# Norms by token columns, summed squares on VectorE, first loads by halves of the features

### Which function is being tuned?

```python
def rms_norm(x, g=None):
    xf = x.astype(jnp.float32)
    y = xf * lax.rsqrt(jnp.mean(xf * xf, axis=-1, keepdims=True) + EPS)
    ...

def modulate(x, g, shift, scale):
    return rms_norm(x, g) * (1 + scale) + shift

# in each of two layers, also for ctx with csh, csc (not for the last norm)
mod = (silu(c) @ ada_w[layer] + ada_b[layer])     # sh1, sc1, g1, sh2, sc2, g2
x = x + g1 * mixer(modulate(x, norm1_g[layer], sh1, sc1))
x = x + g2 * conv_ffn(modulate(x, norm2_g[layer], sh2, sc2), ...)
```

### What does the change do?

- Tile order at the start: modulation tiles 2 and 0, the first weight tile, tiles 3 and 1, then the other weights. The first norm and the first product run over features 0 to 511 first; the modulation of the rest is computed between the feature slices of that product.
- ScalarE still squares. VectorE adds the squares of slices 0 to 6 into one tile (`sum_square`). TensorE sums this tile and the last square over the partitions into one column per 128 tokens (`sum_tokens`), so that root and reciprocal are of 128x4 (128x2 at the last norm).
- VectorE multiplies the identity by each column, and matmuls of ones by these diagonals spread the result over all partitions in PSUM, where the scaling reads it (`spread_tokens`).
- A tiny root ahead of time loads ScalarE's table. Filler matmuls of 128x384, whose result isn't used, stand before each norm's first product (`warm`).

```diff
-    MPLACE = [SL_C, SL_B, SL_B + 1, SL_H] + [SL_C] * 20
+    MPLACE = [SL_B, SL_C, SL_B + 1, 2] + [SL_C] * 20
+    MCOPY = {0: 1, 1: 1, 2: 0, 3: 0}
+    MPREV = {3: 2, 1: 0, 4: 3, 5: 1}
...
+    dg0 = [sum(NT[i] // P for i in range(q)) for q in range(5)]
+    sqacc = [(zb[1] if q == 2 else wk[3][:, 0:512])[:, 0:NT[q]] for q in range(4)]
+    rdg = wk[2][:, 0:512]
...
-        def square(q, k):
-            e.wait_ge(s_sq, KC * q + k + 1)
-            ins = e.matmul(bank(("sq", q))[:, 0:NT[q]], onesd[:, :], part[k % 2][:, 0:NT[q]], start=k == 0,
-                           stop=k == KC - 1, skip_group_check=True)
-            ins.then_inc(s_squsd if k < KC - 1 else fullsem(("sq", q)))
-            if k == KC - 1:
-                held.discard(full["sq", q][0])
+        def warm(pt, n):
+
+            for _ in range(n):
+                e.matmul(pt[:, 0:384], ident, konst[:, 0:384], start=True, stop=True)
+
+        def sum_tokens(q):
+
+            pt = take(e, ("ss", q))
+            e.wait_ge(s_sqsum, 6 * q + 6)
+            e.wait_ge(s_sq, KC * q + KC)
+            for t in range(NT[q] // P):
+                e.matmul(pt[:, t:t + 1], sqacc[q][:, P * t:P * t + P], onesd[:, 0:1], start=True, stop=False)
+                ins = e.matmul(pt[:, t:t + 1], part[1][:, P * t:P * t + P], onesd[:, 0:1], start=False, stop=True)
+            ins.then_inc(fullsem(("ss", q)))
+
+        def spread_tokens(q, n):
+
+            pt = take(e, ("rr", q), hold=True)
+            warm(pt, n)
+            for t in range(NT[q] // P):
+                e.wait_ge(s_rdiag, dg0[q] + t + 1)
+                ins = e.matmul(pt[:, P * t:P * t + P], ones[:, :], rdg[:, P * t:P * t + P], start=True, stop=True)
+            ins.then_inc(fullsem(("rr", q)))
...
+        def abreast(names, T, ws, ready, pair_=None, q=None, n=0):
+
+            pts = [take(e, name, hold=q == 0) for name in names]
+            warm(pts[0], n)
             for k in range(KC):
                 ready(k)
                 r = hpart(k, 0, T) if pair_ is None else half(pair_, slice(None), k)
@@ -457,27 +481,37 @@
                     ins = mm3(e, pt[:, 0:T], half(w, slice(None), k, slice(P * c, P * c + P)), r, k == 0, k == KC - 1)
                     if k == KC - 1:
                         ins.then_inc(fullsem(name))
+            if q is not None:
+                held.discard(full["rr", q][0])
+                if q == 0:
+                    for name in names:
+                        held.discard(full[name][0])
...
-        take(e, ("sq", 0), hold=True)
-        for k in range(KC):
-            square(0, k)
+        sum_tokens(0)
+        spread_tokens(0, 0)
         e.wait_ge(s_s2, 1)
+        e.wait_ge(s_konst, 16)
+        mod_rows(2)
+        mod_fold(2)
         mod_rows(0)
-        mod_rows(1)
-        e.wait_ge(s_konst, 16)
         mod_fold(0)
-        mod_rows(2)
-        mod_fold(1)
-        mod_rows(3)
-        mod_fold(2)
-        mod_fold(3)
-
-
-        e.wait_ge(s_wlo, cum[1])
-        abreast([("f", c) for c in range(4)], 512, [(wpair(0), c) for c in range(4)],
-                lambda k: e.wait_ge(s_hlo, hz0[0] + 2 * k + 2))
+
+
+        def first_rows(k):
+            if k == 2:
+                mod_rows(3)
+            if k == 3:
+                mod_fold(3)
+            if k == 4:
+                mod_rows(1)
+                mod_fold(1)
+            e.wait_ge(s_wlo, k // 2 + 1)
+            e.wait_ge(s_hlo, hz0[0] + 2 * k + 2)
+
+        e.wait_ge(s_raw[0], landed[0])
+        abreast([("f", c) for c in range(4)], 512, [(wpair(0), c) for c in range(4)], first_rows, q=0, n=2)
...
-                if i or c:
-                    square(1, 4 * i + c - 1)
             wlast[3 + i] = filled(("eo", 4 * i + 3))
-        square(1, KC - 1)
         mod_rows(10)
+        sum_tokens(1)
         mod_fold(10)
+        spread_tokens(1, 0)
...
+                    abreast(names, T, [(wpair(t, v), c) for c in range(2) for v in range(2)], ready_h, q=q, n=3)
...
+        sum_tokens(3)
+        spread_tokens(3, 2)
...
+            if m % 12 in (2, 3, 8, 9):
+                n, h = m % 12 // 6, m % 2
+                g = col(("n1", "n2")[n], 8 * l + 4 * h, 4).unsqueeze(2).to_broadcast([P, 4, 2])
+                o = amuls[l][:, 16 * n + 8 * h:16 * n + 8 * h + 8].rearrange("p (c v) -> p c v", v=2)
                 e.wait_ge(*emptied(("fold", m)))
-                amul_at[l, n] = mark(e.scalar_tensor_tensor(o, m3[:, 24 * n + 8:24 * n + 16, :], 1.0, g, ADD, MULT))
+                amul_at[l, n, h] = mark(e.scalar_tensor_tensor(o, m3[:, c0:c0 + 4, :], 1.0, g, ADD, MULT))
...
+        def sum_square(q, k):
+            e.wait_ge(s_sq, KC * q + k + 1)
+            if k > 1:
+                e.wait_ge(s_sqsum, 6 * q + k - 1)
+            e.tensor_tensor(sqacc[q], sqacc[q], part[k % 2][:, 0:NT[q]], ADD).then_inc(s_sqsum, 1)
+
+        def norm(q, between):
 
             l, n, T = q // 2, q % 2, NT[q]
-            r = wk[2][:, 0:T]
-            e.wait_ge(*emptied(("sq", q)))
-            at = mark(e.reciprocal(r, r))
+            nt = T // P
+            e.wait_ge(*emptied(("ss", q)))
+            at = mark(e.reciprocal(nrm[:, 4:4 + nt], nrm[:, 0:nt]))
+            e.wait_ge(*at)
+            for t in range(nt):
+                e.tensor_scalar(rdg[:, P * t:P * t + P], ident, nrm[:, 4 + t:5 + t], None, MULT).then_inc(s_rdiag, 1)
             if q == 0:
-                mod_tail()
-            e.wait_ge(*at)
-            e.wait_ge(*amul_at[l, n])
+                mod_add(2)
+                mod_add(0)
 
             def scale(k):
                 h = wk[(0, 1, 3)[k % 3]]
+                if k == 0:
+                    e.wait_ge(*filled(("rr", q)))
+                if k % 4 == 0:
+                    e.wait_ge(*amul_at[l, n, k // 4])
                 if k >= 3:
                     e.wait_ge(s_hlo, hz0[q] + (T // L) * (k - 2))
                 for i in range(T // L):
                     hs = slice(L * i, L * i + L)
                     e.scalar_tensor_tensor(h[:, hs], xT[:, k, hs], amuls[l][:, 16 * n + 2 * k + i:16 * n + 2 * k + i + 1],
-                                           r[:, hs], MULT, MULT).then_inc(s_hz, 1)
+                                           bank(("rr", q))[:, hs], MULT, MULT).then_inc(s_hz, 1)
 
             scale(0)
             for k in range(KC):
-                if k + 1 < KC:
+                early = k + 1 < KC and (q, k) != (0, 3)
+                if early:
                     scale(k + 1)
                 h = wk[(0, 1, 3)[k % 3]]
                 for i in range(T // L):
@@ -1144,6 +1184,11 @@
                     e.wait_ge(s_hhi, hz0[q] + (T // L) * k + i + 1)
                     e.scalar_tensor_tensor(hs_[1][:, k, hs], h[:, hs], modcol(l, 3 * n, k, i),
                                            hs_[0][:, k, hs].bitcast(F32), ADD, SUB).then_inc(s_hlo, 1)
+                between(k)
+                if k + 1 < KC and not early:
+                    scale(k + 1)
+            e.wait_ge(s_hz, hz0[q + 1])
+            e.tensor_copy(nrm[:, 9:10], nrm[:, 4:5]).then_inc(freesem(("rr", q)), 1)
 
         def gated_add(name, c, l, part_, T):
             e.wait_ge(*filled(name))
@@ -1153,17 +1198,18 @@
             ins.then_inc(freesem(name), 1)
 
 
-        def mod_tail():
-            e.wait_ge(s_cols, 16)
-            mod_copy(1)
-            mod_add(0)
-            mod_add(1)
-            mod_copy(3)
-            mod_add(2)
-            mod_add(3)
-            lo(0)
-
-        norm(0)
+        def first_parts(k):
+            if 1 <= k <= 4:
+                lo(0, k - 1, k)
+            if k == 3:
+                mod_add(3)
+                mod_add(1)
+
+        e.wait_ge(s_cols, 16)
+        e.wait_ge(s_konst, 16)
+        for k in range(1, KC - 1):
+            sum_square(0, k)
+        norm(0, first_parts)
...
+                if i or c >= 2:
+                    sum_square(1, 4 * i + c - 1)
                 gated_add(("eo", 4 * i + c), 4 * i + c, 0, 2, 512)
...
-            if k >= 2:
-                e.wait_ge(s_squsd, 7 * q + k - 1)
-            e.activation(part[k % 2][:, 0:NT[q]], xT[:, k, 0:NT[q]], ACT.Square).then_inc(s_sq, 1)
+            if k == 0 and q == 2:
+                e.wait_ge(*filled(("fold", 15)))
+            if k >= 3:
+                e.wait_ge(s_sqsum, 6 * q + k - 2)
+            e.activation(part[k % 2][:, 0:NT[q]] if k else sqacc[q], xT[:, k, 0:NT[q]], ACT.Square).then_inc(s_sq, 1)
 
         def root(q):
-            e.wait_ge(*filled(("sq", q)))
-            e.activation(wk[2][:, 0:NT[q]], bank(("sq", q))[:, 0:NT[q]], ACT.Sqrt,
-                         bias=epsc[:, 0:1]).then_inc(freesem(("sq", q)), 1)
-
-        def shift(q):
+            e.wait_ge(*filled(("ss", q)))
+            e.activation(nrm[:, 0:NT[q] // P], bank(("ss", q))[:, 0:NT[q] // P], ACT.Sqrt,
+                         bias=epsc[:, 0:1]).then_inc(freesem(("ss", q)), 1)
+
+        def shift(q, k0=0, k1=KC):
...
+        e.activation(nrm[:, 8:9], epsc[:, 0:1], ACT.Sqrt)
```

(118 more changed lines are left out.)

5 lines of the change are left out of this document (removed).

### What does the profiler show before the change?

How to read it: one execution, slowest core, us unless ns; L and a number is a source line. 1 busy time by engine, 2 the same in 40 slices (tenths; PEclk the granted TensorE clock), 3 DMA queues, 4 the chain that set the end, 5 groups by cost and what they waited for, 6 DMA issues and landing times.

```text
span 2252.2 us, 27159 instructions
## 1 busy us (share of the span) xinstructions
PE 2095.5 (93%) x11544; PEld 1395.0 (62%) x11544; DVE 840.4 (37%) x1522; ACT 585.4 (26%) x997; POOL 71.7 (3%) x119
## 2 busy tenths in 40 slices
PE   6988999999899988999999989999899989999997
PEld 3766888878677568999988954333334334434332
DVE  4353634352386455765446631111111121111112
ACT  3222423242243455644446411000000000000001
POOL 0000000000000230000032000000000000000000
PEclk8999999999999999999999999999999999999999
DMA  9543334332422464546441888999999999999996
GB/s 364 187 150 111 107 119 144 106 115 85 158 85 84 153 210 145 179 154 199 169 150 57 323 351 373 422 428 427 428 427 427 427 428 428 427 427 427 428 416 282
DMA packets 163330, 592.87 MB, mean 263 GB/s; under 512 B 9058, under 2 KB 82786, under 8 KB 137732
## 3 DMA queue, kind: packets, MB, share of 16 engines
q1 hardware_dynamic: 161540, 589.68, 66.3%
q10 hardware_dynamic: 1664, 1.39, 0.2%
HBM read 590.00 MB, written 1.05 MB: 262 GB/s over the span
## 4 chain that ended last, share of the span: by engine, by line
PE 76%; DMA 14%; DVE 5%; ACT 3%; issue 1%; SPq 1%; ACTq 0%; DVEq 0%
PE ps L959 22%; PE ps L285 14%; PE ps L287 14%; PE ps L286 14%; DMA ring<-in_w_up_dram 10%; PE ps L906 3%; DMA ring<-in_ada_w_dram 3%; PE ps L925 2%; DVE wr L1093 2%; PE ps L419 2%; ACT big L2030 1%; DMA ring<-in_w_down_dram 1%; DMA ring<-in_even_w_in_dram 1%; SPq L2170 1%; PE ps L433 1%
## 5 line engine op out<-in xcount | busy, mean ns | idle before, releaser
L959 PE MATMUL ps<-ring,big 128*64 128x512 f32 x3024 | 683.1, 606 | 58.5 <-DMA ring<-in_w_up_dram 38.7
L959 PEld LDWEIGHTS ps<-ring,big 128*64 128x64 f32 x3024 | 246.7, 139 | 470.5 <-issue 461.2
L285 PE MATMUL ps<-h_hi,wr 128*128 128x512 f32 (+1 forms) x960 | 340.7, 355 | 29.6 <-DVE h_lo L1145 25.3
L1093 DVE TENSOR_TENSOR wr<-ring,wr 128x1024 fp32r<-128x1024 f32 (+1 forms) x248 | 285.8, 1211 | 136.9 <-ACT wr L1743 136.8
L286 PE MATMUL ps<-h_lo,wr 128*128 128x512 f32 (+1 forms) x960 | 332.7, 347 | 0.0
L287 PE MATMUL ps<-h_hi,wr 128*128 128x512 f32 (+1 forms) x960 | 332.4, 346 | 0.0
L1743 ACT CAST wr<-ring 128x1024 fp32r<-128x1024 f32 (+1 forms) x248 | 238.7, 1033 | 125.6 <-PE ps L287 101.6
L285 PEld LDWEIGHTS ps<-h_hi,wr 128*128 128x128 f32 x960 | 184.6, 192 | 61.5 <-issue 34.9
L286 PEld LDWEIGHTS ps<-h_lo,wr 128*128 128x128 f32 x960 | 184.7, 192 | 23.7 <-issue 2.9
L287 PEld LDWEIGHTS ps<-h_hi,wr 128*128 128x128 f32 x960 | 184.4, 192 | 22.0
L2030 ACT ACTIVATE big<-ps,s 128x128 f32<-128x128 f32 x64 | 24.0, 456 | 359.2 <-PE ps L906 359.2
(11 more groups left out here) (320 smaller groups left out, 2614.3 us busy)
## 6 DMA issues: line engine op xcount, KB each, us to landing
ring<-in_w_gate_dram SPq DMA_DIRECT2D x62, 2048.0 KB, 22.1
ring<-in_w_up_dram SPq DMA_DIRECT2D x59, 2048.0 KB, 18.5
ring<-in_w_down_dram SPq DMA_DIRECT2D x58, 2048.0 KB, 22.1
ring<-in_ada_w_dram SPq DMA_DIRECT2D x24, 2048.0 KB, 10.8
ring<-in_ffn_w_up_dram SPq DMA_DIRECT2D x44, 1024.0 KB, 7.6
ring<-in_ffn_w_down_dram SPq DMA_DIRECT2D x16, 1408.0 KB, 6.1
ring<-in_w_in_dram SPq DMA_DIRECT2D x9, 2048.0 KB, 8.0
ring<-in_odd_w_qkv_dram SPq DMA_DIRECT2D x6, 2048.0 KB, 8.2
```

The costliest lines, as they stand in the source:

```text
L285: e.matmul(o, l[0], r[0], start=first, stop=False)
L959: ins = e.matmul(pts[hf][HALF[z], :], lhs[:, k, HALF[z]], wt, start=k == 0, stop=False, skip_group_check=True)
L1093: e.tensor_tensor(wr[:, x], ring[:, x], h.bitcast(F32), SUB).then_inc(s_wlo, 1)
```

### What were the times without the change?

| | before |
|---|---|
| median of 3 runs | 2254.89 us (2252.93 to 2259.2) |
| profiled execution, its own time | 2254.24 us |
| its span in the profile | 2252.2 us |
| busy: TensorE / VectorE / ScalarE | 93% / 37% / 26% |
| chain that ended last: PE / DMA / DVE / ACT | 76% / 14% / 5% / 3% |
| granted TensorE clock, 0 to 30 / 30 to 46.4 / 46.4 to 70.2 us | 0.94 / 0.60 / 0.92 |
| granted TensorE clock, 212 to 222 / 222 to 240 us | 0.94 / 0.85 |
| DMA share, 0 to 46 / 300 to 600 / 1400 to 2252 us | 0.99 / 0.35 / 0.98 |

### What was predicted before the run?

TensorE limits around the first block's norms, idle during each chain. Start 7.5, second norm 4.5 + 6 + 1, third 5.5 + 6, last 1.5 + 2.5 + 4.5 + 1, together 40 us, less 3: 2218 us, range 2207 to 2236.

### Faster or slower?

New time over old: 0.9871, so faster.

| | before | after |
|---|---|---|
| median | 2257.05 us (4 runs, 2252.93 to 2261.45) | 2227.84 us (4 runs, 2226.17 to 2231.08) |
| profiled execution, its own time / span | 2254.24 / 2252.2 us | 2231.08 / 2229.0 us |
| PE / DVE / ACT busy | 2095.5 / 840.4 / 585.4 us | 2085.7 / 846.1 / 585.3 us |

The ratio is 0.9871 with a 95% interval of 0.9855 to 0.9888: 29 us, or 1.3%, less. The two profiled spans differ by 23.2 us, because the profiled execution of before is among its quicker ones and that of after is the slowest of its four. What follows is read from the traces and so explains these 23 us; the other 6 us lie in the spread of single executions.

The account below looks back on a forecast made before the run.

Parts of the forecast that it names:

- the parts of the sum: Whole kernel: start 7.5 us, second norm 4.5 + 6 + 1, third 5.5 + 6, last 1.5 + 2.5 + 4.5 + 1, together 40.
- the 3 us taken off: Whole kernel: 3 us deducted from the summed 40 us gain for new waits, giving 2218 us.
- the squares' matmuls leaving TensorE: At the norms: ones-matmuls leave TensorE, some 6 us at second and third each, about 2.5 at the last.
- the start term: First stage: weight tile moved up, half the products start near 30 instead of 46.45, stage ends about 7.5 us earlier.
- The second and third norm: Second: chain 4.5, squares 6, fillers 1 us; third: chain with table load moved ahead 5.5, squares 6 us.
- The last norm: Before the last norm's products: chain 1.5 us, squares' matmuls 2.5, TensorE's waits for squares 4.5, fillers 1.
- The fillers: Before the norms' first products: keep the clock up, about 1 us at two norms, nothing at the third.
- The shift lasted to the end: After the first block: later loads are released by buffers, so the time gained lasts to the end.
- The strongest way to slower: Norm stages: VectorE's sums delay weight splits about 4 us each, TensorE held up as much again; 2263 us, slower 0.02.
- Its other half: Slower case: fillers and the gap between feature halves hold up TensorE by as much again as the about 4 us.

### Why was the prediction right?

The forecast was 2218 us, range 2207 to 2236, and 2227.84 us was measured against 2257.05 before. Direction and main mechanism held; the gain was 29 us where 37 had been forecast from the 2254.89 us then known, and one term of the sum, the start, came out with the wrong sign. On the traces the parts of the sum, 40 us together, came to 23.8: 7.5 forecast at the start were 2.1 lost, 11.5 at the second norm were 9.2, 11.5 at the third 10.0, 9.5 at the last 6.9. All missed to the same side, and the time lies in the range because of its width and the 3 us taken off, not because each part was right.

**The main cause, the squares' matmuls leaving TensorE, was read rightly.** Before the change each norm had eight matmuls of ones over the squares, seven of them between products of an engine that was busy there all the time, each standing 0.87 us in its way at 512 tokens, about 6 us per norm. Before the last norm the in-order TensorE also waited 3.58 us for a square whose input VectorE delivered only after a weight split of 5.5 us. With nothing but the sums put back on TensorE, the kernel took 2252.12 us (ratio 0.9971), so about 24 of the 29 us were gone; in its profiled execution, the slowest of ten, the second block began 1.0 us earlier than before the change instead of 23.8. With VectorE's sums alone in the old kernel it took 2241.95 us (ratio 0.9932), and the second block began 14.6 us earlier. So the sums are needed for most of the gain, and are half and more of it by themselves. The two numbers need not add up to one whole, as the rest of the change is worth less without them: with all eight squares summed in columns TensorE lost another 5.3 us at the start. VectorE's sums fell into its idle time as forecast: it was busy 5.7 us more in all. The one wait of TensorE for a weight split that grew, from 0.98 to 2.72 us in the third norm's stage, lies behind the norm, where VectorE has no squares to add.

**The failed step is the start term, "half of the products can start near 30 instead of 46.45 ... the stage ends about 7.5 us earlier".** It rested on loading the first weight tile two places earlier and running the first product over half of the features first. The first product started at 36.47 instead of 46.45, and the stage ended 2.1 us later than before. The forecast took the loads as the only limit. They had come in time (with a wide root TensorE waited for the weight tile only until 27.5, as forecast), but what follows them was slower in two ways. TensorE came to the first modulation tile at 22.11, behind column sums and spreading that took from 15.67 to 22.1, with pairs of column matmuls 0.43 us apart where it is 0.22 at the second norm; VectorE had the second tile's columns at 31.2. With a wide root and reciprocal TensorE took up the tile at 19.30, and the first product started at 32.52, 3.95 us earlier. Even that is 5.0 us behind the landing of the weights, for their split, the scaling, the shift and the low part, where the forecast had left 2.7. In the middle, the tile for the second feature half was asked of TensorE only at 52.23, and its way over copy, columns, scaling, shift and low part left a hole until 58.76; after it the first dozen matmuls ran at a granted clock of 0.52 (58.4 to 64 us). The stage ended at 72.15 before the change, at 72.10 with VectorE's sums alone, at 68.60 with the order by halves and wide root and reciprocal, at 74.24 with the whole change, and at 74.55 with the old order and the narrow root. So the order by halves is worth 3.5 us with a wide root and next to nothing with the narrow one, and the narrow chain cost the start 5.6 us: 3.95 before the first product, and the rest after it, where the first products ran at a granted clock of 0.53 (36.4 to 40 us) and with a wide root at 1.00. The other 4 us of the 7.5 were not there with a wide root either, which had the same hole in the middle (46.68 to 53.23).

**The second and third norm were forecast at 11.5 us each and brought 9.2 and 10.0.** The sums over squares were sized at 6 us; put back, they cost 5.1 and 5.7. The chain from last square to first scaling went from 9.04 to 5.00 us at the second norm, 4.0 where 4.5 had been put, and from 9.86 to 5.00 at the third, 4.9 where 5.5 had been put. At the second norm only half of it belongs to the narrow root: with wide root and reciprocal it was 7.03 us. The other 2.0 us come from what stands around it, as a wide root in the old order again took 9.04. Before, the modulation tile was computed behind the last square's matmul, and ScalarE copied it ahead of the root; now it fills the wait for that square.

**The last norm was forecast at 9.5 us and brought 6.9.** The waits went as forecast: the output projection ran without a wait for squares. But the chain, forecast 1.5 us shorter, became longer: from the last square to the first product 8.26 us, where it was 5.78. The fillers, counted with 1 us to the good, held the spreading up by 1.5 us and the first product by another 1 us at a granted clock of 0.53. Without fillers the chain took 5.03 us, and with them but at a clock of 1.00 it took 5.06. VectorE's sums alone, with the old chain and no fillers, brought 9.1 us at this norm.

**The fillers elsewhere were worth somewhat more than forecast.** They were put at 1 us for the second norm and nothing for the third; taken out, the profiled execution lost 1.7 and 0.9 us there. In the second norm's first products the clock was 1.00 with them and 0.50 without. In all the second block began 1.1 us later without them; the medians, 2231.3 against 2227.84 us, do not settle what they are worth.

**The shift lasted to the end**, as forecast: 23.8 us at the beginning of the second block, 23.2 us in the spans. This is no rule for every execution: with the sums put back on TensorE the profiled one was 1.0 us ahead of that of the kernel before there, and 4.6 us behind it at the end.

The strongest way to slower, VectorE's sums delaying the weight splits, did not come about. Its other half, that the gap between the feature halves and the fillers hold TensorE up, did in part: at the start and at the last norm. The 3 us taken off for new waits were too few against the 9.6 us missed at the start.

### What carries over to other kernels?

A small helper matmul between the products of a full TensorE costs its own time and, as the engine runs in order, also the wait for whatever feeds it: look for such rows whose idle time is ended by another engine, and let an idle engine collect the pieces so that one matmul is left at the end. Before narrowing a long operation, price what spreads its result again: here a reciprocal of 3.35 us became 0.18 us, and the chain got only 2.0 us shorter. The spreading also takes TensorE's time in order: where TensorE had other work to do during the wide reciprocal, as at the start, the narrow form made it 2.8 us late for that. Work that is independent of the chain belongs into the chain's waits, and filler work behind, not ahead of, the instruction that the next stage waits for.

### What did the runs show of the hardware?

- A 128x1 product is not cheap. With a 128x128 operand to be loaded for each, its two records were 0.22 us apart from the next pair at the second norm (212.41, 212.63, 212.85), and four of them for 512 tokens stood in TensorE's way about as long as one ones-matmul over 512 (0.87 us). The Trainium skill (TensorE: Matmul & The Clock Gate, "LDWEIGHTS (loading the stationary operand)") has the load's time go by the operand's columns; by its formula, an estimate of 107 ns for 128. The spacing in the trace agrees, with 0.11 us from one load to the next, though the record of a load lasts 0.19 us, so that they overlap.
- Half speed is not always in the clock column. For 15.6 to 19.3 us, TensorE's first work after an idle start, the column says 1.00, but pairs of 128x1 records took 0.56 us and stood 0.43 us apart, against 0.38 and 0.22 at the second norm.
- The clock fell in one execution and stayed in another with the same instructions: at the last norm it was 0.53 in the profiled execution of the changed kernel and 1.00 in that with the old start order, after the same products and short idle times of 1.7 and 1.4 us. The Trainium skill (TensorE: Matmul & The Clock Gate, "Part 1: The HAM clock gate") calls the number of slow matmuls variable from run to run. These traces are of two kernels that are alike only around this norm; they fit that, and do not show more.
- Whether each column's first matmul clears on its own or only the bank's first did not change the time beyond the noise (2253.09 and 2252.12 us), but in the former not all squares counted. The Trainium skill (PSUM — Partial Sum Buffer, "The four PSUM rules") has a clearing matmul clear the marks of the whole bank, so that a later one overwrites; the two runs agree.
- VectorE scaled as fast with the factor in PSUM as with it in SBUF: four halves in 1.66 and 1.67 us.
